# Differential attention scores as three rounded products, with X parked in DRAM

### Which function is being tuned?

```python
def block(args):                       # one block of 128 queries
    q_blk, start = args
    q_pos = start + jnp.arange(Q_BLOCK)
    dist = jnp.abs(q_pos[:, None] - pos[None, :]).astype(jnp.float32)
    bias = -slopes[:, None, None] * dist
    logits = jnp.einsum('bqhcd,bkhcd->bhcqk', q_blk, k).astype(jnp.float32) * scale
    p = jax.nn.softmax(logits + bias[None, :, None], axis=-1)
    attn = p[:, :, 0] - lam * p[:, :, 1]
    return jnp.einsum('bhqk,bkhe->bqhe', attn.astype(v.dtype), v)
```

### What was edited?

Query and key features are kept as a rounded and a low part: ScalarE writes the rounded part with the gain, VectorE the low part. Each logits product becomes three fp32r products on 64-row tiles, interleaved over the two halves, where it was one fp32 product. The low part of the keys takes X's place in SBUF; X is stored to a DRAM tensor before the stage and loaded back after the last logits. The bias slabs of heads 1 to 7 move from ScalarE to GpSimd.

```diff
-    KF = sb("KF", [P, DC, SEQ], R0 + 32768)
-    QF = sb("QF", [P, DC, SEQ], R0 + 49152)
+    KH = sb("KH", [P, DC, SEQ], R0 + 32768, F32R)
+    KL = sb("KL", [P, DC, SEQ], 0, F32R)
+    QH = sb("QH", [P, DC, SEQ], R0 + 49152, F32R)
+    QL = sb("QL", [P, NT, D], R0 + 16384, F32R)
+    ROWS_KEPT, ROWS_BACK = 48, 64
+    x_kept = nc.dram_tensor("x_kept", (NT, P, D), F32, kind="Internal").ap()
...
+    def heads_hi_act(A, tag, dst, gain, b0):
+        for k in range(DC):
+            A.e.wait_ge(*at(tag, "ttp", k + 1))
+            A.e.activation(dst(k), PS[:, b0 + k % 4, :], ACT.Copy, scale=gain).then_inc(sem(tag, "hi"), 1)
+
+    def heads_lo_dve(V, tag, dst, hi, gain, b0):
+        for k in range(DC):
+            V.e.wait_ge(*at(tag, "hi", k + 1))
+            low, ps, high = dst(k), PS[:, b0 + k % 4, :], hi(k).bitcast(F32)
...
+            V.e.scalar_tensor_tensor(low, ps, gain, high, ALU.mult, ALU.subtract).then_inc(sem(tag, "tev"), 1)
+
     def dlog_pe(e, m):
         h, t = divmod(m, NT)
         b = 2 * (m % 2)
         if m >= 2:
             e.wait_ge(S("ds"), 2 * (m - 1))
-        for c in range(2):
-            r = slice(DHD * c, DHD * c + DHD)
-            e.matmul(PS[:, b + c, :], QF[r, h, t * P:t * P + P], KF[r, h, :], start=True, stop=True).then_inc(S("dl"), 1)
+        rows = [slice(DHD * c, DHD * c + DHD) for c in range(2)]
+        q_hi = lambda r: QH[r, h, t * P:t * P + P]
+        q_lo = lambda r: QL[r, t, h * P:h * P + P]
+        for l, k, first in ((q_hi, KH, True), (q_hi, KL, False)):
+            for c, r in enumerate(rows):
+                e.matmul(PS[:, b + c, :], l(r), k[r, h, :], start=first, stop=False)
+        for c, r in enumerate(rows):
+            e.matmul(PS[:, b + c, :], q_lo(r), KH[r, h, :], start=False, stop=True).then_inc(S("dl"), 1)
...
-                if (m == 3 or m % NT == 1 and m > NT) and m // NT + 1 < DH:
-                    bias(m // NT + 1)
...
+    def dbias_pool(G, h):
+        if h >= 2:
+            G.e.wait_ge(S("ds"), 2 * NT * (h - 1))
+        slope = 2.0 ** (-8.0 * (h + 1) / DH)
+        G.e.tensor_scalar(BIAS[h % 2][:, :], DIST[:, :], -slope / DSC, None, ALU.mult).then_inc(S("dbias"), 1)
+
     def dnorm_pool(G):
...
+        e.wait_ge(S("dbias"), 1)
+        e.wait_ge(*at("dv", "done", 2 * NT))
+        dbias_pool(G, 1)
         for h in range(DH):
+            if h + 2 < DH:
+                dbias_pool(G, h + 2)
...
+    def keep_x(e):
+        e.wait_ge(*at("dn01", "ev", 8))
+        for t in range(NT):
+            e.dma_start(x_kept[t], X[:, t, :]).then_inc(S(f"rows_in{t}"), 16)
+
+    def return_x(e):
+        e.wait_ge(S("dl"), 2 * NM)
+        for t in range(NT):
+            e.wait_ge(S(f"rows_in{t}"), ROWS_KEPT)
+            e.dma_start(X[:, t, :], x_kept[t]).then_inc(S(f"rows_in{t}"), 16)
...
+                for t in range(NT):
+                    V.e.wait_ge(S(f"rows_in{t}"), ROWS_KEPT)
+                heads_lo_dve(V, "dk", lambda k: KL[:, k, :], lambda k: KH[:, k, :], col("diff_k_gain"), 4)
+
+                def query_lo(s):
+                    if s == 3:
+                        heads_lo_dve(V, "dq", lambda k: QL[:, :, k * P:k * P + P], lambda k: QH[:, k, :],
+                                     col("diff_q_gain"), 0)
...
+                if i == gemms["dk"][0][0][0][0] + 3:
+                    keep_x(e)
+                if i == gemms["do"][0][0][0][0] + 5:
+                    return_x(e)
```

More of the change, by code:

```diff
@@ L845, in evac @@
         def evac(gi, b, n):
+            if name == "do" and gi == 0:
+                V.e.wait_ge(S(f"rows_in{b}"), ROWS_BACK)
             o = X[:, b, gi * 512:gi * 512 + 512]
@@ L2033, in build @@
     NM = DH * NT
+    def heads_hi_act(A, tag, dst, gain, b0):
[6 more added lines that the diff above has]
+            low, ps, high = dst(k), PS[:, b0 + k % 4, :], hi(k).bitcast(F32)
+            if len(low.shape) == 3:
+                ps, high = (v.rearrange("p (t q) -> p t q", t=NT) for v in (ps, high))
+            V.e.scalar_tensor_tensor(low, ps, gain, high, ALU.mult, ALU.subtract).then_inc(sem(tag, "tev"), 1)
     def dlog_pe(e, m):
@@ L2153, in out @@
                 .then_inc(S("dov"), 1)
[L2155 to L2160, removed]
         def values(b):
@@ L2460, in turn_shares @@
         n = DH if tag == "do" else nt
-        shares(tag, "turn", gvar=1 if tag == "do" else n, grstd=n, gn=DH if tag == "do" else nt, ttp=DC, tev=DC, hi=DC if tag == "do" else 0)
+        shares(tag, "turn", gvar=1 if tag == "do" else n, grstd=n, gn=DH if tag == "do" else nt, ttp=DC, tev=DC,
+               hi=DC if tag in ("dk", "dq", "do") else 0)
     norm_shares("n0", NT, True)
@@ L2599, in scalar_program @@
                 side("dq", copy_out(A, "dq", to_tok(TOKQ)))
-                turn_act(A, "dk", lambda k: KF[:, k, :], NT, lambda k: col("diff_k_gain"))
+                heads_hi_act(A, "dk", lambda k: KH[:, k, :], col("diff_k_gain"), 4)
                 def query_turn_act(s):
@@ L2604, in query_turn_act @@
                         dbias_act(A)
-                        turn_act(A, "dq", lambda k: QF[:, k, :], NT, lambda k: col("diff_q_gain"), 0)
+                        heads_hi_act(A, "dq", lambda k: QH[:, k, :], col("diff_q_gain"), 0)
                 gemm_side(A, "dv", split_hi, copy_out(A, "dv", to_tok(VV)), only=0)
@@ L2675, in vector_program @@
                 side("dq", beside=group_norm_beside(V, "dk", TOKK, "dk"))
-                side("dv", beside=group_norm_beside(V, "dq", TOKQ, "dq"))
+                for t in range(NT):
[5 more added lines that the diff above has]
+                                     col("diff_q_gain"), 0)
+                gemm_side(V, "dv", split_lo, None, beside=group_norm_beside(V, "dq", TOKQ, "dq"), ahead=query_lo)
                 dattn_dve(V)
@@ L2802, in _ @@
                         .then_inc(S("rows_in0"), 16)
-            e.wait_ge(S("rows_in0"), 32 + 16 * 2 * NT)
+            e.wait_ge(S("rows_in0"), ROWS_BACK + 16 * 2 * NT)
 def host_constants():
```

### What does the profiler show before the change?

The page is one execution under the profiler, slowest core; times in us unless marked ns, Lnnn a source line. Parts: engine busy times, 40 slices in busy tenths (PEclk is TensorE's granted clock), DMA queues, the critical chain, the costliest instruction groups (busy, mean ns, idle before and its releaser), DMA issues.

```text
span 1768.3 us, 29693 instructions
## 1 busy us (share of the span) xinstructions
PE 1700.9 (96%) x12781; PEld 1393.5 (79%) x12781; DVE 1045.2 (59%) x1312; ACT 814.6 (46%) x1233; POOL 448.2 (25%) x403
## 2 busy tenths in 40 slices
PE   7998899999999999999999999999999999999999
PEld 6877787778887787888877887668888888788877
DVE  5477666545343565675677445874534356675667
ACT  5243555535553334443445235874554243453343
POOL 2001222120010373225410211450010066114620
PEclk9999999989999999999999999999999999999999
DMA  7210000133331475356533222003421375356623
GB/s 251 84 48 1 4 4 28 51 132 131 103 112 48 163 242 198 134 200 217 185 133 115 95 96 72 1 1 119 143 80 63 96 250 198 135 192 237 207 98 141
DMA packets 116925, 212.70 MB, mean 120 GB/s; under 512 B 4247, under 2 KB 50938, under 8 KB 116794
## 3 DMA queue, kind: packets, MB, share of 16 engines
q1 hardware_dynamic: 103239, 159.59, 26.8%
q0 software_dynamic: 13264, 51.09, 8.0%
q10 hardware_dynamic: 291, 0.12, 0.0%
HBM read 185.62 MB, written 25.17 MB: 119 GB/s over the span
## 4 chain that ended last, share of the span: by engine, by line
PE 71%; DVE 11%; ACT 7%; POOL 5%; issue 3%; DMA 3%; DVEq 0%; POOLq 0%; ACTq 0%
PE PS L440 46%; PE PS L547 10%; POOL DW L680 3%; DMA diff_dn<-DW 2%; DVE WLO L406 1%; ACT WHI L395 1%; PE PS L1908 1%; DVE SS L2211 1%; PE PS L1877 1%; PE PS L1220 1%; PE PS L946 1%; PE PS L1371 1%; PE PS L1333 1%; DVE AT L2223 1%; PE PS L2042 1%
## 5 line engine op out<-in xcount | busy, mean ns | idle before, releaser
L406 DVE TENSOR_TENSOR WLO<-WRAW,WHI 128x2048 fp32r<-128x2048 f32 (+1 forms) x106 | 248.7, 2357 | 296.5 <-ACT WHI L395 296.5
L440 PE MATMUL PS<-HIS,WHI 128*128 128x512 f32 x856 | 335.0, 391 | 4.2 <-DVE LOS L2386 1.5
L440 PE MATMUL PS<-HIS,WLO 128*128 128x512 f32 x856 | 333.2, 389 | 0.0
L440 PE MATMUL PS<-LOS,WHI 128*128 128x512 f32 x856 | 333.1, 389 | 0.0
L395 ACT ACTIVATE WHI<-WRAW 128x2048 fp32r<-128x2048 f32 (+1 forms) x107 | 203.1, 1907 | 230.5 <-PE PS L440 182.8
L440 PE MATMUL PS<-WHI,HIS 128*128 128x512 f32 x608 | 241.3, 397 | 1.1 <-DVE LOS L737 1.1
L440 PE MATMUL PS<-WLO,HIS 128*128 128x512 f32 x608 | 238.4, 392 | 0.0
L440 PE MATMUL PS<-WHI,LOS 128*128 128x512 f32 x608 | 238.0, 391 | 0.0
L440 PEld LDWEIGHTS PS<-HIS,WHI 128*128 128x128 f32 x856 | 160.7, 188 | 41.6 <-issue 3.2
L440 PEld LDWEIGHTS PS<-HIS,WLO 128*128 128x128 f32 x856 | 160.7, 188 | 33.6
L440 PEld LDWEIGHTS PS<-LOS,WHI 128*128 128x128 f32 x856 | 160.7, 188 | 33.1 <-issue 0.2
(11 more groups left out here) (326 smaller groups left out, 2845.5 us busy)
## 6 DMA issues: line engine op xcount, KB each, us to landing
WRAW<-ffn_w_up SPq DMA_DIRECT2D x88, 512.0 KB, 5.0
RW<-ffn_w_down POOLq DMA_DIRECT2D x22, 1024.0 KB, 7.3
diff_dn<-DW POOLq DMA_DIRECT2D x22, 1024.0 KB, 5.3
WRAW<-cross_wkv SPq DMA_DIRECT2D x16, 1024.0 KB, 5.0
PW<-diff_dn SPq DMA_DIRECT2D x8, 1536.0 KB, 8.9
WRAW<-diff_w_in SPq DMA_DIRECT2D x12, 1024.0 KB, 5.2
WRAW<-ab_w_in SPq DMA_DIRECT2D x10, 1024.0 KB, 5.6
PW<-diff_dn SPq DMA_DIRECT2D x8, 1280.0 KB, 7.6
```

What stands on the lines that cost most here:

```text
L406: V.e.tensor_tensor(part(WLO[place(i)], i), part(WRAW[raw_slot[i]], i), part(WHI[place(i)], i).bitcast(F32), ALU.subtract).then_inc(S("w_l ...
L440: mm = e.matmul(o, l, r, start=(si == 0 and kk == 0 and q == 0), stop=(si == len(steps) - 1 and kk == nk - 1 and q == 2))
```

### What were the times without the change?

| | us |
|---|---|
| Median of 3 runs | 1769.76 |
| Lowest and highest | 1765.81, 1771.49 |
| Span of the profiled execution | 1768.3 |
| TensorE busy | 1700.9 (96%) |
| VectorE busy | 1045.2 (59%) |
| ScalarE busy | 814.6 (46%) |
| GpSimd busy | 448.2 (25%) |

### Did it help?

About level: a run takes 0.28% more time than it did.

The changed kernel takes 1775.48 us (median of 9 runs, 1772.91 to 1777.85), the kernel before 1769.04 us (9 runs beside it). The ratio is 1.0028, with a 95% interval of 1.0016 to 1.004: about 3 to 7 us slower. The profiled execution took 1777.85 us, with a span of 1776.0.

What follows compares the result with a forecast made beforehand. The prediction took TensorE to bound the attention at about 2.89 us a step, VectorE hardly less and taking over once logits shrink. 9.0 us gained, 4.5 lost: 1769.8 to 1765.3, predicted 1765 us, range 1757 to 1775.

Steps and rivals of the forecast that it cites:

- GpSimd's disturbance: Attention stage: six bias slabs moved to busy GpSimd, with VectorE's scalings running longer beside its work, cost 2.5 us, a guess.
- ScalarE's relief: Attention stage: ScalarE's bias slabs, 0.84 us each, two early ones on the chain, give about 1.5 us.
- the gain of the logits: Attention stage: shorter logits give back 6.4 us in the steady loop and 1.1 us in the first three steps.
- the steady loop: Attention, 1100 to 1176 us: VectorE's waits for logits, 6.4 us, are all that shorter logits can give back.
- the first three steps: Attention steps between GEMM parts on TensorE: shorter logits give 3 x 0.4, booked as another 1.1 us.
- The loop: Attention: each step goes round transposes, product with V, next logits, then VectorE; TensorE needs about 2.89 us a step.
- Three overlapping pairs: Logits of each attention step: three overlapping pairs of rounded products take about 0.7 us, 0.4 less a step.
- VectorE takes over at once: Attention's steady loop: once logits shrink, VectorE sets the pace, limiting the gain to its 6.4 us of waits.
- X's way back: Loading X back: falls where the DMA share is 0.00, weights split three slabs ahead; nothing charged.
- The turn of the keys: Ahead of the attention: turns of keys and queries now wait for two engines, cost 2 us, a guess.
- The rival that the prediction named: Attention logits: 64-row products don't overlap, six take 1.37 us, time 1777 us; slower by over 0.3% had chance 0.19.

### Why was the prediction wrong?

The forecast was 4.5 us faster (1765 us, range 1757 to 1775). The kernel became about 6 us slower by the medians, just above that range.

**The main cause of the loss: moving the bias slabs to GpSimd.** With them put back on ScalarE, the stretch from the value product to the output product took 135.95 us instead of 139.62. So the move costs 3.7 us here and turns a gain of 2.1 us into a loss of 1.5. In the kernel before, with its longer logits, moving the slabs alone cost 2.3 us (138.09 to 140.42). The prediction charged 2.5 us for GpSimd's disturbance and credited 1.5 for ScalarE's relief, a net cost of 1.0. ScalarE's two early slabs stood on the chain of the kernel before, but taking them out did not shorten the attention. In the kernel before the first eight steps, start to start of VectorE's combinations of the two softmax halves, took 25.1 us with ScalarE's slabs and 25.4 with GpSimd's. And a slab is dearer on GpSimd, 2.46 us against 0.94 on ScalarE. The timeline of the changed kernel shows the price (start, us, engine, line, op, out<-in):

```profile
1145.78 2.46 POOL L2282 TENSOR_SCALAR BIAS<-DIST 128x896 f32<-128x896 f32 x1
...
1145.86 1.39 DVE L2240 SCALAR_TENSOR_TENSOR AT<-SS,SM 128x512 f32<-128x512 f32 x1
...
1147.18 0.68 DVE L2228 CUSTOM_DVE_ANT_0 SS<-PS,BIAS 128x512 f32<-128x512 f32 x1
1147.31 0.42 PEld L2077 LDWEIGHTS PS<-KC,AT 128*128 128x128 f32 x4 [1.51 <-DVE AT L2240]
```

The slab starts just before a combination, this takes 1.39 us instead of 0.75, and TensorE's transposes wait for it. The slab follows GpSimd's normalisation, which the head's own output sets off, so the two meet in the same way head after head: six of the seven slabs held a combination, for 1.39 to 1.51 us in all. That GpSimd's work does it, and not what ScalarE lost, was shown with each slab written twice on GpSimd and ScalarE left as it was: the same stretch grew by another 3.1 us. A part of that is a single wait of VectorE for a late slab, 2.3 us; in the later heads, without it, a head took 0.37 us longer.

**The term that was furthest off: the gain of the logits.** The prediction booked 7.5 us for shorter logits, 6.4 in the steady loop and 1.1 in the first three steps (3 x 0.4, which is 1.2). With the slabs on ScalarE, as in the kernel before, the attention gained 2.1 us. Three things went into it:

- The loop was read wrongly. The prediction had every step pass over TensorE and back to VectorE. The chain of the kernel before passes over TensorE once in a head of four steps; so does that of the changed kernel with the slabs on ScalarE. So a head gains what one step saves: it takes 11.25 us instead of 11.48 (steps 8 to 28), 0.2 us.
- All 6.4 us of VectorE's waits for logits were booked as gain. But such a wait holds for all that TensorE does before, transposes and product with V too, and only the part by which the logits shrink goes. In the later heads it fell from 0.57 to 0.43 us, once a head; over the attention and the parts beside it all waits for logits fell from 10.9 to 8.9 us. About 2.0 of the 6.4 us were a single wait, up to 1101.56 us, for logits that stood behind a part of the value product, and no part of the steady loop.
- Three overlapping pairs were estimated at 0.7 us. They take 0.90: the first two pairs 0.66 and the third 0.24. The overlap of the two 64-row halves, on which the estimate rested, is real, since six products one after another would take 1.37 us, an estimate from the 2.75 us of twelve. The saving is 0.2 us a step and not 0.4. The Trainium skill's page TensorEngine Tiling (Array Packing), Key Properties, says that tiles operate independently and can load weights and multiply in parallel, and the trace agrees: at 1145.27 us of the changed kernel two loads of 0.18 us lie within 0.19 us, and the six products of 0.39 to 0.50 us within 0.95.

Where TensorE takes the chain over in two heads that follow each other (start, us, what), in the kernel before and then in the changed kernel with the slabs on ScalarE:

```profile
1143.82 0.66 PE PS L2051 x4
...
1155.25 0.66 PE PS L2051 x4
```

```profile
1128.62 0.66 PE PS L2077 x4
...
1139.87 0.66 PE PS L2077 x4
```

"VectorE takes over at once" was too strong as well. In the changed kernel, where a held combination puts the logits of two steps on the chain, leaving out the third product still shortened the stretch by 4.5 us.

**The term that was put at nothing: X's way back.** It was charged nothing, because the DMA queues are idle in the attention and weights are split three slabs ahead. That was the wrong place to look. The transfer stands in the queue behind a weight load, and this load waits for a split that ScalarE and VectorE reach only after the attention. The last logits were done by 1185 us, the transfer went out at 1209.26 and landed at 1215.7. VectorE's first residual sum then waited for X, and TensorE for the PSUM bank that this sum frees. Issued one slab earlier in the queue, right after the last logits, it delays nobody, and the stretch behind the attention is 1.9 us shorter.

**The turn of the keys was charged too much.** The charge was 2 us for keys and queries, a guess. The turn of the keys costs 1.1 us in every kernel that has it, and that of the queries nothing: from the restart of the value product after the keys' turn to the first logits, a stretch that holds the queries' turn, it is 40.4 us before and after. The timeline of the kernel after shows why the keys' turn is not free:

```profile
1045.22 1.91 PE L952 MATMUL PS<-KC,TOKK 128*128 128x128 f32 x16
...
1045.91 4.98 ACT L2045 ACTIVATE KH<-PS,COLS 128x512 fp32r<-128x512 f32 x8
1046.72 4.70 DVE L2054 SCALAR_TENSOR_TENSOR KL<-PS,COLS,KH 128x512 fp32r<-128x512 f32 x7 [7.95 <-ACT KH L2045]
...
1047.53 2.63 PE L952 MATMUL PS<-KC,TOKK 128*128 128x128 f32 x16 [0.40 <-DVE KL L2054]
```

The first sixteen transposes take 1.91 us, the second sixteen 2.63, because each bank comes free only when VectorE has made its low part, one every 0.66 us.

**The account.** Key turn 1.1, logits -2.1, slabs on GpSimd 3.7, X's return 2.0: 4.6 us by the trace, over three stretches that follow each other (the key product and its turn, the values and the attention, the output and the cross query product). Against the forecast of -4.5 the logits are off by 5.4 us, the slabs by 2.7, X by 2.0 and the turns by 0.9 the other way. The medians differ by 6.4 us, with an interval of about 3 to 7. In the two profiled executions 3.1 us more come from dips of TensorE's clock in parts that the change leaves alone. The 1.8 us between 4.6 and 6.4 go with the clock too, as far as the runs tell. The granted clock, averaged over an execution, had a median of 0.992 of the full clock in the nine runs after, and of 0.994 in 52 runs of the kernel before that were taken beside the experiments (median 1770.6 us, where the nine beside the changed kernel took 1769.04). At 0.992 the kernel after took 1776.8 us in the mean (5 runs) and the kernel before 1772.6 (3); at 0.994 it was 1774.5 (2) and 1770.5 (17). So at an equal clock the change costs about 4 us. Whether the change itself brings on more dips is not shown. With the slabs on ScalarE and X issued earlier, the kernel takes 0.9998 (0.9988 to 1.0009) of the time before, with the three stretches 1.0 us shorter.

**The rival that the prediction named** as the strongest way to the other side, rounded 64-row products that don't overlap, did not come about. That its time, 1777 us, lies near the measured 1775.48 is chance: the kernel got slower by terms that the sum held as small or as nothing, and the gain that was to pay for them was booked too high.

### What carries over to other kernels?

Moving work to an engine with idle time is not free when it disturbs the one that sets the pace: look at how long the pacing engine's instructions take beside the receiving engine's, and at how the two fall together in time. A transfer is as early as its place in the issuing queue; read what the entry ahead of it waits for, not how idle the DMA engines are. And in a loop that crosses two engines, an engine's wait for the other is not the gain to be had from shortening the other: count how often the chain passes over the shortened part, and take the saving that many times.

### What did the runs show of the hardware?

VectorE's combination is held by the first 0.72 us of a GpSimd slab, not by all of its 2.46 us. In the timeline of the changed kernel above the combination starts 0.08 us after the slab and ends 1.47 us after the slab's start, that is 0.75 us, its undisturbed time, after the first 0.72 us of the slab; the slab runs on for another 0.99 us. All six combinations that a slab of this kernel held ended so, 1.47 to 1.48 us after the slab's start, also those that began just ahead of it (the changed kernel's timeline):

```profile
1157.69 1.51 DVE L2240 SCALAR_TENSOR_TENSOR AT<-SS,SM 128x512 f32<-128x512 f32 x1
1157.73 2.46 POOL L2282 TENSOR_SCALAR BIAS<-DIST 128x896 f32<-128x896 f32 x1
```

With each slab written twice, a combination that lay wholly inside the second one took its 0.75 us. GpSimd and VectorE in that run, from their timelines:

```profile
1149.37 2.45 POOL L2284 TENSOR_SCALAR BIAS<-DIST 128x896 f32<-128x896 f32 x1
```

```profile
1149.64 0.67 DVE L2236 SCALAR_TENSOR_TENSOR SM<-SM 128x1 f32<-128x1 f32 x1
1150.35 0.75 DVE L2240 SCALAR_TENSOR_TENSOR AT<-SS,SM 128x512 f32<-128x512 f32 x1
```

Here the scaling of one column ahead of it was held: 0.67 us for what takes 0.22 alone. It works the other way round too: in the same run a combination that began at 1104.05 us, 0.11 us ahead of a slab, took its 0.75 us, and the slab took 2.95 us instead of 2.45. The 0.72 us go with the slab: the normalisation's multiplications, 1.04 us long, held such a scaling to within 0.02 us of their own end. VectorE's bias step, which reads the logits from PSUM and only the bias from SBUF, is not held: 0.685 us in the mean after, 0.688 before, and without the third product 0.69 us for one that began at 1103.36 us, 0.52 us into a slab. The Trainium skill's page SBUF — State Buffer, Who interferes with whom, says that a VectorE instruction with two SBUF inputs contends with a GpSimd instruction that reads SBUF, and one with at most one such input outside certain modes does not; the trace agrees in which instruction is held. The Trainium skill's page SBUF — State Buffer, SBUF: two separate sides, says that the one that starts first has the shared pair of ports for the whole instruction. By that rule the combination at 1145.86 us could not have ended before the slab's end at 1148.24; it ended at 1147.25, so the measurement does not agree. Nor does it for the combination that began at 1157.69 us, just ahead of its slab, and was held all the same. Why the slab lets VectorE go after 0.72 us, no run tested.
